# Next pair's squares summed on VectorE, one product with ones a tile in place of sixteen

### What does this kernel compute?

```python
def rms_norm(x, g):
    xf = x.astype(jnp.float32)
    y = xf * lax.rsqrt(jnp.mean(xf * xf, axis=-1, keepdims=True) + EPS)
    return (y * g.astype(jnp.float32)).astype(x.dtype)

h = rms_norm(x, ln_mix_pre[l])
...
g = jnp.einsum("bsd,df->bsf", hf, w_gate[l])
up = jnp.einsum("bsd,df->bsf", hf, w_up[l])
```

### What was edited?

The 16 squared chunks of a tile are added up on VectorE, in f32 in the buffer `tt7`, where ScalarE has put the first; the last sum is written in bf16. TensorE then makes one product with ones for the tile. ScalarE squares two chunks a group, in groups 1 to 8 for the first tile and 15 to 22 for the second; VectorE adds them in the group behind, after the sum S4. The product with ones stands behind P7 of groups 11 and 25, Ln and Exp at the end of groups 12 and 26. The store of the first root stands ahead of the load of chunk 16 where it stood ahead of chunk 21.

```diff
+NEXT_AT = {n + 14 * t + 1: (t, 2 * n) for t in range(2) for n in range(8)}
...
-                    if p == 0 and 2 <= n < 34:
-                        t, kc = divmod(n - 2, KC)
-                        b = bank("nx_stat", t, keep=True) if kc == 0 else ps("nx_stat", t)
-                        q.wait_ge(ac.sem, ac.at("nx_sq", t, kc))
-                        ones_mm(b[:], sqv("nx_sq", t, kc), kc == 0, kc == KC - 1).then_inc(
-                            mm.sem, mm.tick(("nx_stat", t, kc), ("sq", "nx_sq", t, kc)))
-                        if kc == KC - 1:
-                            bank_ring.give("nx_stat", t)
+                    if p == 0 and n - 3 in NEXT_AT and NEXT_AT[n - 3][1] == KC - 2:
+                        t = NEXT_AT[n - 3][0]
+                        b = bank("nx_stat", t)
+                        q.wait_ge(dv.sem, dv.at("nx_acc", t))
+                        ones_mm(b[:], sqv("nx_acc", t), True, True).then_inc(mm.sem, mm.tick(("nx_stat", t), ("sq", "nx_acc", t)))
...
-                    if p == 0 and 1 <= n < 33:
-                        t, kc = divmod(n - 1, KC)
-                        out = sq_take("nx_sq", t, kc, lo=2)
-                        c = next_in[(n - 1) % 4]
-                        q.wait_ge(c.sem, c.at("nx", t, kc))
-                        act(AF.Square, out, nxb((n - 1) % 4), ("nx_sq", t, kc))
-                    if p == 0 and 2 <= n < 34 and (n - 2) % KC == KC - 1:
-                        t = (n - 2) // KC
-                        q.wait_ge(mm.sem, mm.at("nx_stat", t, KC - 1))
-                        if t == 1:
-                            q.wait_ge(rs_io[0].sem, rs_io[0].at("rs_out", 0))
+                    if p == 0 and n in NEXT_AT:
+                        t, lo = NEXT_AT[n]
+                        for kc in (lo, lo + 1):
+                            if kc == 0 and t == 1:
+                                q.wait_ge(rs_io[0].sem, rs_io[0].at("rs_out", 0))
+                            out = Tt[7][:] if kc == 0 else sq_take("nx_sq", t, kc, lo=2)
+                            c = next_in[kc % 4]
+                            q.wait_ge(c.sem, c.at("nx", t, kc))
+                            act(AF.Square, out, nxb(kc % 4), ("nx_sq", t, kc))
+                        if lo == KC - 2:
+                            sq_ring.take("nx_acc", t, lo=2)
+                    if p == 0 and n - 4 in NEXT_AT and NEXT_AT[n - 4][1] == KC - 2:
+                        t = NEXT_AT[n - 4][0]
+                        q.wait_ge(mm.sem, mm.at("nx_stat", t))
                         rsqrt(("nx_stat", t), D, Tt[7][:], ("nx_rs", t))
...
+                    if p == 0 and n - 1 in NEXT_AT:
+                        t, lo = NEXT_AT[n - 1]
+                        for kc in (lo, lo + 1):
+                            if kc == 0:
+                                continue
+                            q.wait_ge(ac.sem, ac.at("nx_sq", t, kc))
+                            own()
+                            out = sqv("nx_acc", t) if kc == KC - 1 else Tt[7][:]
+                            tt(out, Tt[7][:], sqv("nx_sq", t, kc), ALU.add, ("sq", "nx_sq", t, kc),
+                               ("nx_acc", t) if kc == KC - 1 else ("nx_sum", t, kc))
...
-                        if n == 21:
+                        if n == KC:
```

### Where does the old version spend its time?

How to read it: one execution, slowest core, us unless ns; L and a number is a source line. 1 busy time by engine, 2 the same in 40 slices (tenths; PEclk the granted TensorE clock), 3 DMA queues, 4 the chain that set the end, 5 groups by cost and what they waited for, 6 DMA issues and landing times.

```text
span 2487.0 us, 31150 instructions; the slowest of 8 cores (2479.2 to 2487.0 us)
## 1 busy us (share of the span) xinstructions
PE 2418.3 (97%) x11480; PEld 1094.3 (44%) x11480; DVE 1102.3 (44%) x1655; ACT 648.0 (26%) x1200; POOL 180.5 (7%) x325
## 2 busy tenths in 40 slices
PE   6899999999999999999999999999999999999995
PEld 2344444444444444444444444444444444444442
DVE  4766647445454542112146772654545545300113
ACT  2233444122333231111122334432222222111110
POOL 0000000000000001101101000000000000000110
PEclk9999999999999999999999999999999999999998
DMA  9599599678888887756848626856544444444673
GB/s 214 98 134 131 184 250 205 128 131 148 143 146 143 139 131 196 227 191 190 231 83 136 124 89 237 211 136 107 91 90 86 85 85 87 143 160 148 183 208 97
DMA packets 70436, 369.75 MB, mean 149 GB/s; under 512 B 7696, under 2 KB 10000, under 8 KB 41872
## 3 DMA queue, kind: packets, MB, share of 16 engines
q0 software_dynamic: 47248, 302.53, 59.2%
q1 hardware_dynamic: 23040, 65.23, 8.1%
HBM read 496.19 MB, written 65.54 MB: 226 GB/s over the span
## 4 chain that ended last, share of the span: by engine, by line
PE 91%; DVE 4%; DMA 3%; issue 1%; ACT 1%; SPq 0%; DVEq 0%; POOL 0%; ACTq 0%; POOLq 0%
PE bank L74 91%; DMA F<-xt 2%; DVE XG L86 1%; DMA unit<-wst_in 1%; DVE F L86 1%; DVE F L80 1%; ACT tt L77 0%; DVE unit L80 0%; DVE XG L80 0%; SPq L92 0%; ACT F L77 0%; ACT L77 0%; DVEq L71 0%; DVE tt L80 0%; DVE F L83 0%
## 5 line engine op out<-in xcount | busy, mean ns | idle before, releaser
L74 PE MATMUL bank<-XG,unit 128*128 128x512 bf16 x7360 | 1622.9, 380 | 16.5 <-DVE XG L86 8.4
L74 PEld LDWEIGHTS bank<-XG,unit 128*128 128x128 bf16 x7360 | 719.6, 98 | 891.8 <-issue 32.6
L74 PE MATMUL bank<-F,unit 128*128 128x512 bf16 x3408 | 747.6, 379 | 3.1 <-ACT F L77 2.7
L77 ACT ACTIVATE tt<-bank 128x512 f32<-128x512 f32 (+2 forms) x615 | 366.2, 597 | 1405.3 <-PE bank L74 1259.6
L74 PEld LDWEIGHTS bank<-F,unit 128*128 128x128 bf16 x3408 | 333.2, 98 | 406.1 <-issue 5.2
L80 DVE TENSOR_TENSOR tt<-tt 128x512 f32<-128x512 f32 (+1 forms) x120 | 83.0, 692 | 571.2 <-ACT tt L77 555.0
L80 DVE TENSOR_TENSOR bank<-bank,tt 128x512 f32<-128x512 f32 x152 | 106.3, 700 | 361.8 <-PE bank L74 361.8
L80 DVE TENSOR_TENSOR unit<-unit 128x1024 bf16<-128x1024 bf16 x352 | 229.4, 687 | 31.8 <-PE bank L74 12.1
L80 DVE TENSOR_TENSOR F<-bank,tt 128x512 bf16<-128x512 f32 x138 | 95.2, 691 | 118.4 <-PE bank L74 99.6
L92 POOL DMA_DIRECT2D unit<-wst_gu x92 | 48.7, 529 | 1030.1 <-PE bank L74 1030.1
L77 ACT ACTIVATE F<-bank 128x512 f32<-128x512 f32 x188 | 108.1, 578 | 42.7 <-PE bank L74 34.9
(11 more groups left out here) (46 smaller groups left out, 450.0 us busy)
## 6 DMA issues: line engine op xcount, KB each, us to landing
unit<-wst_gu POOLq DMA_DIRECT2D x92, 1024.0 KB, 10.3
unit<-wd_bf POOLq DMA_DIRECT2D x64, 1024.0 KB, 6.3
unit<-wst_in POOLq DMA_DIRECT2D x32, 1024.0 KB, 11.6
unit<-wo_bf POOLq DMA_DIRECT2D x32, 1024.0 KB, 9.1
unit<-wd_bf POOLq DMA_DIRECT2D x32, 768.0 KB, 5.8
wd_bf<-wst_dn POOLq DMA_DIRECT2D x32, 704.0 KB, 15.5
F<-xt SPq DMA_DIRECT2D x32, 512.0 KB, 11.2
yT<-XG SPq DMA_DIRECT2D x21, 512.0 KB, 6.7
```

The costliest lines, as they stand in the source:

```text
L74: return self.engine.matmul(out, **kw) if self.engine is not None else Nothing()
L77: return self.engine.activation(**kw) if self.engine is not None else Nothing()
```

### What were the times without the change?

| what | value |
|---|---|
| median of 3 runs | 2489.92 us |
| the profiled execution, time / span | 2488.56 us / 2487.0 us |
| TensorE busy in the span | 2418.3 us (97%) |
| VectorE busy / ScalarE busy | 1102.3 us (44%) / 648.0 us (26%) |
| granted clock, slowest core | 0.993 |
| 560 to 600 us (gate and up, first pair): TensorE / VectorE / ScalarE busy | 40.00 / 20.00 / 10.50 us |
| DMA engines' busy share in the same 40 us | 0.89 |

### What did the forecast say?

The prediction took TensorE to bound the stage in which the change acts. From 2489.9 us it took 6.5 us for 30 matmuls, added 0.5 us for the roots and nothing for DMA: about 2483.9 us, between 2481.5 and 2487.5 us.

### Did it help?

Run time stayed within half a per cent, down by 0.19%.

The changed kernel took 2486.33 us, the median of 19 runs, beside 2490.36 us for 19 runs of the kernel before. Runs in which a die was held at a lower granted clock are in the medians, and in no ratio, mean over cores or profile here. The ratio is 0.9981, with a 95% interval from 0.9974 to 0.9988: 4.7 us less, between 3.0 and 6.5 us.

A forecast was written before the change was run, and what follows sets the result against it.

The forecast's parts named there:

- 12.30 us a group over 57 matmuls: TensorE, stage where the change acts: each matmul taken out saves 0.216 us, not 0.38 us; 30 net save 6.5 us.
- the 30 adds are free: VectorE, two adds a group: about 0.7 us each, some 1.5 us with waits, lying off the path.
- a few tenths late: VectorE, up group: the product waiting for P4 comes at worst a few tenths late; nothing on TensorE needs it soon.
- The wait forecast for the moved roots: Ln and Exp at the end of a gate group, before Silu and P6's copy: up to 0.5 us wait, twice.
- The rival, doubled chunk loads on busy DMA engines: DMA 0.89 busy: late chunks or units cost TensorE about 1 us in 16 groups, about 2499 us; no separate chance.
- the step from the stage to the end: Whole kernel: the stage's 6.5 us saving less 0.5 us wait comes off the total in full, giving 2483.9 us.

### Why was the prediction right, and where it was a little off?

**The main cause: TensorE ran the gate and up stage of the first pair without a stop, and 30 of its matmuls were taken out of it.** The forecast was 12.30 us a group over 57 matmuls, 0.216 us for each, 30 of them 6.5 us. The stage, measured between two idle gaps of TensorE that every kernel here has (0.86 us in the first group, 0.94 us ahead of the last block), shrank from 458.67 to 452.24 us, by 6.43 us. With 28 products with ones left out of the old kernel and nothing else changed, it shrank by 6.04 us; with 30 products put back into the new kernel, it was 458.67 us again and the ratio to the old kernel 1.0002. So the number of slots is the cause, and neither where the squares and sums lie nor the bank that came free.

**The slot, not the duration, was the price.** A row shows 0.38 us for one matmul, which would have made 11.4 us of 30. The runs show 0.214 to 0.216 us. The Trainium skill, TensorE: Matmul & The Clock Gate, in the section "Wait — 56ns, not 53.3ns?", has 215.7 ns from start to start for 512 columns at 2.4 GHz; this trace agrees, with 12.30 / 57 = 0.2158 us at a granted clock of 1.00 in the stretches read.

**That the 30 adds are free was right.** VectorE's timeline, core 3 of the new kernel, ahead of the first bank sum of an up group (the forecast calls it a gate group):

```profile
604.02 2.68 DVE L80 TENSOR_TENSOR unit<-unit 128x1024 bf16<-128x1024 bf16 x4
606.81 1.49 DVE L80 TENSOR_TENSOR tt<-tt 128x512 f32<-128x512 f32 x2
612.12 0.70 DVE L80 TENSOR_TENSOR bank<-bank,tt 128x512 f32<-128x512 f32 x1 [3.82 <-PE bank L74]
```

The two adds, 1.49 us, came out of an idle time that was 5.63 us before, and 3.82 us are left ahead of the next sum. In every second group a product that waits for P4 follows, ahead of which VectorE had been idle for 1.31 us; the forecast had it come a few tenths late. The same core, such a group with adds and one behind the last add:

```profile
592.73 2.69 DVE L80 TENSOR_TENSOR unit<-unit 128x1024 bf16<-128x1024 bf16 x4
595.52 1.49 DVE L80 TENSOR_TENSOR tt<-tt 128x512 f32<-128x512 f32 x2
596.93 0.68 DVE L80 TENSOR_TENSOR F<-bank,tt 128x512 bf16<-128x512 f32 x1
...
616.90 2.69 DVE L80 TENSOR_TENSOR unit<-unit 128x1024 bf16<-128x1024 bf16 x4
620.68 0.69 DVE L80 TENSOR_TENSOR F<-bank,tt 128x512 bf16<-128x512 f32 x1 [1.09 <-PE bank L74]
```

With adds the product starts 4.20 us after the weight sums begin, without them 3.78 us: 0.42 us late, and no matmul of TensorE waits for it.

**The wait forecast for the moved roots, 0.5 us over the two, was not there.** ScalarE's timeline at the end of group 12, core 3 of the new kernel:

```profile
651.73 1.28 ACT L77 ACT_TABLE_LOAD   x1
653.02 0.60 ACT L77 ACTIVATE tt<-bank 128x512 f32<-128x512 f32 x1
653.71 0.63 ACT L77 ACTIVATE tt<-tt 128x512 f32<-128x512 f32 x1
654.36 1.28 ACT L77 ACT_TABLE_LOAD   x1
655.65 0.63 ACT L77 ACTIVATE tt<-tt 128x512 f32<-128x512 f32 x1
656.19 1.55 ACT L77 ACTIVATE tt<-bank 128x512 f32<-128x512 f32 x3
```

Two table loads of 1.28 us stand around Ln and Exp, and the copies for the next group began at 656.19 us. The next weight load began 0.33 us late, at 656.88 us, just behind the first of these copies, but the matmuls run on in one row from 639.62 to 809.02 us. The stage is 0.04 us longer than 30 slots of 0.2158 us would make it, so the two roots can hardly have cost more. The term should have been next to nothing. That the sum lies nearer to the measured time with it than without is luck.

**The rival, doubled chunk loads on busy DMA engines, is a real mechanism of little weight.** It was priced at 1 us in each of 16 groups. In three profiles with doubled loads, 24 core traces, one core waited for a chunk: ScalarE 4.20 us, TensorE 1.15 us, once. With one chunk a group, or with 28 of the 32 loads left out, no core waited for a chunk; the ratios, 0.9979 and 0.9978, can't be told from the new kernel's 0.9981 and 0.9983, and the span of the average core was 2477.9 us with the doubled loads and without 28 of them.

**Where the forecast was off is the step from the stage to the end.** It took the stage's gain, less the roots' wait, off the total, 2483.9 us; the median was 2486.33 us, inside the range given, 2481.5 to 2487.5 us. The ratio gives 4.7 us of the stage's 6.43 us, with an interval, 3.0 to 6.5 us, that holds the forecast's 6.0 us. The spans of the eight cores show where the rest went, in two parts.

The first part is lost on the average core. With both kernels on one chip its span fell by 5.7 us; in the other kernels whose stage is shorter it fell by 5.4 us of 6.04 (28 products left out of the old kernel), 5.9 us (one chunk a group) and 5.7 us (28 loads left out), and with the products put back by nothing (2483.8 and 2483.7 us). So 0.5 to 0.8 us of what the stage gains comes back outside it, each figure with a standard error of 0.2 to 0.3 us, and also where neither loads nor sums were changed. The profiles put it behind the stage, but not in every case: from the stage's last block to the end of the core, the mean over the eight cores was 1526.2 to 1526.7 us in three profiles with the slots in place and 1527.3 us in four of the new kernel and its variants without them, yet 1526.7 us in the old kernel with 28 products left out. Ahead of the stage nothing shifted that the change could be blamed for: the cores reached it at 494 to 504 us in the new kernel's two profiles, and at 495 to 502 us in two of the old one. Which wait gives the time back was not tried.

The second part is the spread. The time is that of the slowest core, and this lay 3.8 us above the average core in the old kernel and 5.0 us in the new one on the same chip, so that the slowest gained 1.2 us less than the average. What widens the spread stays open: it was 4.5 us with the products put back, 4.8 us with one chunk a group and 4.1 us without 28 loads, each with a standard error of 0.3 to 0.5 us.

### What carries over to other kernels?

Where one engine runs a stage without a gap, price an instruction by what a count of them holds in the stream, from start to start over a whole group, and not by its recorded duration; then a change in the count can be told to a few hundredths of a microsecond in the stage. Read such a small change between two marks inside the stage on every core: the spans of single cores here moved by more than the whole gain. Do not expect all of it in the time: of 6.43 us in the stage, 5.7 us reached the average core and 4.5 us the slowest, which is the metric. Work moved to an idle engine is free as long as its place in that engine's order leaves time before the next thing that the busy engine waits for; look also at the loads that come sooner with it.

### What was not expected of the hardware?

- The stage repeats to 0.02 us over cores, chips and executions (458.67 us in 24 core traces of two kernels, 452.23 to 452.25 us in 31 of 32 core traces of three others), while its start lay anywhere from 493 to 504 us over the eight profiles. From its last block to the end a core took 1525.0 to 1529.9 us. The scatter of these kernels lies ahead of the stage and behind it.
- With the chunk loads doubled, the DMA engines' busy share from 540 to 620 us was 0.95 to 1.00 over the cores (0.93 to 0.98 in the second profile), against 0.85 to 0.92 before, and the median landing of a 256 KB load from 515 to 630 us rose from 6.5 to 17.3 us on one core and from 6.0 to 9.2 us to 9.6 to 13.4 us on the others. With the loads doubled and the products put back, the share was only 0.89 to 0.95 and the landing 8.1 to 11.9 us, so that the loads alone do not set either.
